# Dilated attention: values and transposed probabilities in high and low parts, loaded head by head

### What does this kernel compute?

```python
s = jnp.einsum("bhrnqd,bhrnkd->bhrnqk", qb, kb) * (dh ** -0.5)
s = jnp.where(valid, s + alibi, -jnp.inf)
m = jnp.max(s, axis=-1, keepdims=True)
e = jnp.exp(s - m)
l = jnp.sum(e, axis=-1, keepdims=True)
o = jnp.einsum("bhrnqk,bhrnkd->bhrnqd", e, vb) / l      # the product that is changed
lse = (m + jnp.log(l))[..., 0]
...
wts = jax.nn.softmax(jnp.stack(lses, axis=0), axis=0)
o = jnp.einsum("gbhs,gbhsd->bhsd", wts, jnp.stack(outs, axis=0))
```

### What was edited?

The values are evicted from the accumulator twice, by ScalarE as fp32r (high) and by VectorE as the difference (low), and stored as two parts beside each other for each head: 64 high columns, 64 low ones. ScalarE's copy of the transposed probabilities becomes the high part, and a new subtraction on VectorE, `pt_low`, makes the low part; both have a single buffer. A block of keys takes two fp32r products: high probabilities by high and low values (128 columns), and low probabilities by high values (64 columns, added onto the first 64). VectorE adds the two halves of the result when it takes the output. The values are loaded for one head at a time, so twice as often. The evictions of the values use two pairs of staging slots by turns instead of four single slots.

```diff
-KV_PARTS = [("c", 2, 1, "d"), ("r", 4, TT, "adad")]
+KV_PARTS = [("c", 2, 1, "d"), ("r", 4, TT, "dddd")]
...
-        v_dram = scratch("v_dram", (HALVES, TT, P, AH * AD))
+        v_dram = scratch("v_dram", (HALVES, TT, P, AH, 2, AD), F32R)
...
-        def pt_of(n):
-            return arena[:, 8 + n % 2, :]
+        pt_hi, pt_lo = arena_r[:, 8, :], arena_r[:, 9, :]
...
         def out_cols(n, a=0):
-            return slice(256 * (n % 2) + a * AD, 256 * (n % 2) + (a + 1) * AD)
+            return slice(256 * (n % 2) + 2 * a * AD, 256 * (n % 2) + 2 * (a + 1) * AD)
...  GpSimd, qkv_store and v_load
-                if n >= 8:
-                    pool.dma_start(v_dram[h][n - 8], v_slot(h, n - 8)).then_inc(slot_stored[n - 8], 16)
-                    return
                 for part in range(2):
-                    dst = (q_dram if n < 4 else k_dram)[h][part][n % 4]
-                    pool.dma_start(dst, qk_slot(h, n, part)).then_inc(slot_stored[2 * (n % 2) + part], 16)
+                    src = qk_slot(h, n, part)
+                    if n >= 8:
+                        dst, src = v_dram[h][n - 8][:, :, part, :], src.rearrange("p (h d) -> p h d", h=AH)
+                    else:
+                        dst = (q_dram if n < 4 else k_dram)[h][part][n % 4]
+                    pool.dma_start(dst, src).then_inc(slot_stored[2 * (n % 2) + part], 16)
...
-                        if u in (9, 17):
+                        if u > 4 and u % 4 == 1 and u // 4 + 1 < AH:
                             pool.wait_ge(attn["out_psum"], h * UNITS + u - 1)
-                            v_load(h, u // 8 + 1)
+                            v_load(h, u // 4 + 1)
...  TensorE, pv
-                            mm = pe.matmul(SB[3][:, out_cols(n, a)], pt_of(n)[:, (2 * a + c) * P:(2 * a + c + 1) * P], v,
-                                           start=(c == 0), stop=(c == len(values) - 1))
+                            keys = slice((2 * a + c) * P, (2 * a + c + 1) * P)
+                            pe.matmul(out, pt_hi[:, keys], v, start=(c == 0), stop=False)
+                            mm = pe.matmul(out[:, 0:AD], pt_lo[:, keys], v[:, 0:AD], start=False, stop=(c == len(values) - 1))
...  ScalarE, kv_in and pt_copy
-                rgroup(4, TT, sub, lambda tt: v_slot(h, tt), before=lambda tt: slot_free(act, h, tt, 4))
+                rgroup(4, TT, sub, lambda tt: qk_slot(h, 8 + tt, 0), high=v_hi_ok,
+                       before=lambda tt: slot_free(act, h, 2 * (tt % 2), 4 + tt // 2))
...
                     act.wait_ge(attn["pT_psum"], n + 1)
-                    act.activation(pt_of(n)[:, 0:m], SB[2][:, 0:m], ACT.Copy).then_inc(attn["pT_sbuf"], 1)
+                    if n:
+                        act.wait_ge(attn["out_psum"], n)
+                    act.activation(pt_hi[:, 0:m], SB[2][:, 0:m], ACT.Copy).then_inc(attn["pT_high"], 1)
...  VectorE, kv_in, fin (second half, then first half), pt_low and the tick
+                def low(tt, turn, val):
+                    dve.wait_ge(v_hi_ok, TT * h + tt + 1)
+                    slot_free(dve, h, 2 * (tt % 2) + 1, 4 + tt // 2)
+                    dve.tensor_tensor(qk_slot(h, 8 + tt, 1), A[turn % NBANK][:], qk_slot(h, 8 + tt, 0).bitcast(F32),
+                                      ALU.subtract).then_inc(acc_dve, 1)
...
-                        dve.tensor_copy(onat_of(hd // 2)[:, :, i, ch], both_parts).then_inc(attn["out_sbuf"], 1)
+                        dve.tensor_reduce(onat_of(hd // 2)[:, :, i, ch], sums, AXX, ALU.add).then_inc(attn["out_sbuf"], 1)
...
-                    dve.tensor_scalar(onat_of(hd // 2)[:, 0, i, ch], SB[3][:, out_cols(n)],
-                                      sm[:, 22, n % 4:n % 4 + 1], None, ALU.mult).then_inc(attn["out_sbuf"], 1)
+                    sums = SB[3][:, out_cols(n)].rearrange("p (b d) -> p d b", b=2)
+                    o = onat_of(hd // 2)[:, 0, i, ch]
+                    link(dve.tensor_reduce(o, sums, AXX, ALU.add))
+                    dve.tensor_scalar(o, o, sm[:, 22, n % 4:n % 4 + 1], None, ALU.mult).then_inc(attn["out_sbuf"], 1)
...
+                def pt_low(u):
+                    n = h * UNITS + u
+                    m = TOK if h else (u % TT + 1) * P
+                    dve.wait_ge(attn["pT_high"], n + 1)
+                    dve.tensor_tensor(pt_lo[:, 0:m], SB[2][:, 0:m], pt_hi[:, 0:m].bitcast(F32), ALU.subtract).then_inc(attn["pT_sbuf"], 1)
...
                         if u >= 1:
                             fin(u - 1)
+                        if 0 <= u < UNITS:
+                            pt_low(u)
```

More of the change, by code:

```diff
@@ L366, in hybrid_layer @@
         qk_hi_ok = sem("qk_hi_ok")
+        v_hi_ok = sem("v_hi_ok")
         slot_stored = [sem(f"slot_stored{k}") for k in range(4)]
@@ L385, in hybrid_layer @@
             "distance", "log_count", "qk_in0", "qk_in1", "v_in0", "v_in1", "bias_in0", "bias_in1", "scores", "max",
-            "neg_max", "probs", "pT_psum", "pT_sbuf", "out_psum", "out_sbuf", "outT_psum", "outT_sbuf",
+            "neg_max", "probs", "pT_psum", "pT_high", "pT_sbuf", "out_psum", "out_sbuf", "outT_psum", "outT_sbuf",
             "k_class", "stat_out", "stat_in", "merge_diff", "merge_exp", "out_merged", "outT_sum")}
@@ L459, in q_class, with v_ring @@
             return both_orders.rearrange("p b (r c) -> p b r c", r=TT)
-        def v_ring(h, p):
+        def v_ring(h, hd):
             if h == 0:
-                return cT[:, 7 + 4 * (p % 2), :].rearrange("p (c d) -> p c d", d=P)
-            return flat(cT[:, 6 + 4 * (p % 2):8 + 4 * (p % 2), :]).rearrange("p (c d) -> p c d", d=P)
+                return cT_r[:, 7 + 4 * (hd % 2), :].rearrange("p (c d) -> p c d", d=2 * AD)
+            return flat(cT_r[:, 6 + 4 * (hd % 2):8 + 4 * (hd % 2), :]).rearrange("p (c d) -> p c d", d=2 * AD)
         def bias_of(hd):
@@ L471, in prob_of, with vs_ring @@
             return arena[:, 4 + n % 2, :]
-        def pt_of(n):
-            return arena[:, 8 + n % 2, :]
+        pt_hi, pt_lo = arena_r[:, 8, :], arena_r[:, 9, :]
         def onat_of(p):
             return flat(arena[:, 12 + 2 * (p % 2):14 + 2 * (p % 2), :]).rearrange("p (a i d) -> p a i d", a=2, i=TT)
-        def vs_ring(p):
-            return flat(arena[:, 2 + 4 * (p % 2):4 + 4 * (p % 2), :]).rearrange("p (a r d) -> p a r d", a=2, r=TT)
+        def vs_ring(hd):
+            return flat(arena_r[:, 2 + 4 * (hd % 2):4 + 4 * (hd % 2), :]).rearrange("p (a r d) -> p a r d", a=2, r=TT)
         def strided(v):
@@ L499, in qk_slot @@
             return (stage_r, arena_r)[h][:, STAGING[h][2 * (n % 2) + part], :]
-        def v_slot(h, tt):
-            return (stage_of[0], arena)[h][:, STAGING[h][tt], :]
         def slot_free(eng, h, k, uses):
             if uses:
-                eng.wait_ge(slot_stored[k], 16 * (5 * h + uses))
+                eng.wait_ge(slot_stored[k], 16 * (6 * h + uses))
         def staged(eng, h):
             for k in range(4):
-                eng.wait_ge(slot_stored[k], 80 * (h + 1))
+                eng.wait_ge(slot_stored[k], 96 * (h + 1))
         block = ctx.enter_context(nc.Block())
@@ L778, in qk_load, with v_load @@
                         pool.dma_start(queries(h, hd, b)[rows, :], q_dram[h][(a + b) % 2][p][ch, :]).then_inc(s, 16)
-            def v_load(h, p):
-                s = attn["v_in0"] if p % 2 == 0 else attn["v_in1"]
+            def v_load(h, hd):
+                s = attn["v_in0"] if hd % 2 == 0 else attn["v_in1"]
                 for hh in range(h + 1):
                     first = TT - 1 if h and hh == 0 else 0
-                    pool.dma_start(v_ring(h, p)[:, hh * TT + first - (TT - 1) * h:(hh + 1) * TT - (TT - 1) * h, :],
-                                   v_dram[hh][first:, :, p * P:(p + 1) * P].rearrange("i p d -> p i d")).then_inc(s, 16)
+                    pool.dma_start(v_ring(h, hd)[:, hh * TT + first - (TT - 1) * h:(hh + 1) * TT - (TT - 1) * h, :],
+                                   v_dram[hh][first:, :, hd].rearrange("i p a d -> p i (a d)")).then_inc(s, 16)
                     if h:
-                        rows = v_dram[hh].rearrange("i p d -> (i p) d").rearrange("(c r) d -> c r d", r=TT)
-                        pool.dma_start(vs_ring(p)[:, hh, :, :], rows[:, :, p * P:(p + 1) * P]).then_inc(s, 16)
+                        rows = v_dram[hh].rearrange("i p h a d -> (i p) h (a d)").rearrange("(c r) h d -> c r h d", r=TT)
+                        pool.dma_start(vs_ring(hd)[:, hh, :, :], rows[:, :, hd, :]).then_inc(s, 16)
             def bias_load(h, hd):
@@ L1318, in pv @@
                     n = h * UNITS + u
-                    p = hd // 2
-                    ch = slice((hd % 2) * AD, (hd % 2 + 1) * AD)
                     if u >= 1:
@@ L1323, in pv @@
                     pe.wait_ge(attn["pT_sbuf"], n + 1)
-                    if u % 8 == 0:
-                        pe.wait_ge(attn["v_in0"] if p % 2 == 0 else attn["v_in1"], 32 * h + (64 if h else 16) * (p // 2 + 1))
+                    if i == 0:
```

(20 more changed lines are left out.)

### What does the profiler show before the change?

One profiled execution on the slowest core, in us unless ns is written; L12 is line 12 of the kernel. 1 busy time (PEld: TensorE's weight loads), 2 busy tenths in 40 slices (PEclk: granted clock), 3 DMA queues, 4 the chain that ended last, 5 costly groups with the idle time before them and its releaser, 6 DMA issues.

```text
span 2452.7 us, 31975 instructions
## 1 busy us (share of the span) xinstructions
PE 2419.0 (99%) x12800; PEld 2005.9 (82%) x12800; DVE 1239.4 (51%) x2012; ACT 962.9 (39%) x1503; POOL 442.5 (18%) x605
## 2 busy tenths in 40 slices
PE   8999999999999999999999999999999999999997
PEld 7888888888888888888888877888788888888886
DVE  6353334673555534468845475445453536433334
ACT  6332223432333224645434343487253434322222
POOL 1442000201222221122112242332020012100001
PEclk9999999999999999999999999999999999999998
DMA  7644333535322235344344341664343244533331
GB/s 218 195 153 130 95 95 98 161 92 166 95 61 69 70 103 145 114 166 127 87 119 140 93 127 60 166 144 103 123 130 110 86 146 163 172 95 103 95 95 69
DMA packets 333522, 293.04 MB, mean 119 GB/s; under 512 B 14528, under 2 KB 272832, under 8 KB 332864
## 3 DMA queue, kind: packets, MB, share of 16 engines
q1 hardware_dynamic: 297856, 204.56, 28.1%
q0 software_dynamic: 34336, 86.18, 11.6%
q10 hardware_dynamic: 1184, 0.27, 0.1%
HBM read 257.34 MB, written 33.62 MB: 119 GB/s over the span
## 4 chain that ended last, share of the span: by engine, by line
PE 96%; DVE 1%; ACT 1%; issue 1%; POOL 0%; DMA 0%; SPq 0%; DVEq 0%; ACTq 0%; POOLq 0%
PE acc L1066 18%; PE acc L1068 18%; PE acc L1067 18%; PE acc L1092 10%; PE acc L1094 10%; PE acc L1093 10%; PE side L1332 2%; PE side L1147 1%; PE side L1390 1%; PE side L1256 1%; PE side L1313 1%; PE side L1227 1%; PE side L1239 1%; PE side L1293 0%; PE side L1160 0%
## 5 line engine op out<-in xcount | busy, mean ns | idle before, releaser
L2051 DVE TENSOR_TENSOR w_lo<-w_raw,w_hi 128x1024 fp32r<-128x1024 f32 x384 | 474.1, 1235 | 526.1 <-ACT w_hi L1569 524.3
L1569 ACT ACTIVATE w_hi<-w_raw 128x1024 fp32r<-128x1024 f32 x384 | 405.8, 1057 | 557.4 <-PE acc L1094 314.6
L1066 PE MATMUL acc<-ha_hi,w_hi 128*128 128x512 f32 (+1 forms) x960 | 380.8, 397 | 0.0
L1066 PE MATMUL acc<-hb_hi,w_hi 128*128 128x512 f32 x960 | 373.6, 389 | 0.0
L1068 PE MATMUL acc<-hb_hi,w_lo 128*128 128x512 f32 x960 | 373.5, 389 | 0.0
L1067 PE MATMUL acc<-hb_lo,w_hi 128*128 128x512 f32 x960 | 373.4, 389 | 0.0
L1068 PE MATMUL acc<-ha_hi,w_lo 128*128 128x512 f32 (+1 forms) x960 | 368.6, 384 | 0.0
L1067 PE MATMUL acc<-ha_lo,w_hi 128*128 128x512 f32 (+1 forms) x960 | 367.7, 383 | 0.0
L1092 PE MATMUL acc<-w_hi,act_hi 128*128 128x512 f32 x688 | 273.8, 398 | 0.0
L1094 PE MATMUL acc<-w_lo,act_hi 128*128 128x512 f32 x688 | 268.4, 390 | 0.0
L1093 PE MATMUL acc<-w_hi,act_lo 128*128 128x512 f32 x688 | 268.1, 390 | 0.0
(11 more groups left out here) (405 smaller groups left out, 3378.3 us busy)
## 6 DMA issues: line engine op xcount, KB each, us to landing
w_raw<-in_ffn_w_gate SPq DMA_DIRECT2D x88, 512.0 KB, 3.7
w_raw<-in_ffn_w_up SPq DMA_DIRECT2D x88, 512.0 KB, 3.7
w_raw<-in_ffn_w_down SPq DMA_DIRECT2D x88, 512.0 KB, 3.4
w_raw<-in_w_in SPq DMA_DIRECT2D x56, 512.0 KB, 3.8
x_dram<-xbuf POOLq DMA_DIRECT2D x24, 512.0 KB, 3.0
xbuf<-x_dram POOLq DMA_DIRECT2D x24, 512.0 KB, 6.2
w_raw<-in_w_out SPq DMA_DIRECT2D x16, 512.0 KB, 3.5
w_raw<-in_mem_wq SPq DMA_DIRECT2D x16, 512.0 KB, 4.0
```

Source lines behind the costliest of these rows:

```text
L1066: pe.matmul(out, hi[:, k, 0:m], xh[:, k, 0:n], start=(k == 0), stop=False)
L1569: act.activation(w_hi[:, j % RING, :], w_raw[:, j % RING, :], ACT.Copy).then_inc(w_hi_ok, 1)
L2051: dve.tensor_tensor(w_lo[:, j % RING, :], w_raw[:, j % RING, :], w_hi[:, j % RING, :].bitcast(F32), ALU.subtract).then_inc(w_lo_ok, 1)
```

### How long did it take before?

| what | before |
|---|---|
| median of three runs | 2456.7 us (2456.24 to 2456.84) |
| the profiled execution's own time | 2454.38 us |
| its span | 2452.7 us |
| TensorE products, busy | 2419.0 us (99%) |
| VectorE, busy | 1239.4 us (51%) |
| ScalarE, busy | 962.9 us (39%) |
| GpSimd, busy | 442.5 us (18%) |
| chain that ended last, share of TensorE | 96% |
| granted TensorE clock, mean | 0.997 of full speed |
| value products (`pv`), first and last start | 936.4 and 1722.5 us: the first half's from 936.4 on, the second half's from 1583.8 on |

### What was expected?

The prediction took TensorE to set the end in the attention stretches, its transposes newly waiting for VectorE's subtraction. Its terms, 2 + 18 + 6 + 1 = 27 us of added time, led to 2483 us, range 2463 to 2508.

### Did it help?

The edit cost 0.83% of the run time.

The changed kernel takes 2476.4 us (2476.16 to 2476.65, four runs) where the kernel before took 2456.5 us beside it: 20.0 us slower, a ratio of 1.0083 with an interval of 1.0065 to 1.0100.

A forecast was written before the change was run, and what follows sets the result against it.

The forecast's parts named there:

- TensorE's own work: TensorE's value products and transposes: high products of 128 columns and low ones of 64 add about 2 us.
- The loop in the second half: Second-half attention: transposes also wait for VectorE's subtraction, stalling TensorE half a microsecond on average over 32 ticks, 18 us.
- The chain: Second half, scores' end to next transposes: maxima, output sum, subtraction on VectorE, then signalling, 2.35 us.
- 0.15 us of signalling: Last part of the second half's chain, after VectorE's subtraction: some 0.15 us.
- the half microsecond for each of 32 ticks: Second half: average TensorE stall, from 0.26 us behind nine-product sections and 0.95 behind six-product ones.
- The first half: First-half attention: smaller tiles and some longer sections, 32 ticks at 0.2 us of stall, 6 us.
- The term of 0.2 us a tick: First-half attention: TensorE's stall in each of 32 ticks, 0.2 us.
- The staging: Staging of the values: two slots instead of four may hold two evictions for a store, 1 us.
- The other side: Attention: sections mostly hide VectorE's chain, leaving TensorE's 2 us less trimmed gaps; 2456 us; same 0.08, faster 0.04.

### Why was the prediction right?

The forecast was 2483 us in a range of 2463 to 2508, slower by 26 us; 2476.4 us were measured, slower by 20.0. The direction and the mechanism held. The sizes of two terms were off in opposite directions (the second half's waits were forecast too high by 8 us, the first half's too low by 4), so that the total came within 7 us is in part luck.

**The main cause.** TensorE is busy almost all the time in the attention stretches. It does one tick of attention (transposes, value products, scores), then a section of projection products, then the next tick. Its next transposes now wait for a subtraction on VectorE that stands behind the maxima and the output's sum of the same tick. From the end of the scores to the next transposes this chain took 2.20 us in one tick of the second half (from 1713.98 to 1716.18 us of the trace after), while the shortest section of projection products holds 1.4 us. Over both halves TensorE's waits before transposes rose from 2.2 to 21.7 us, and that rise of 19.5 us is nearly the whole of the 21.8 us by which the profiled execution is longer; TensorE's own work with 1.4 and the staging with 1.0 make up the rest. In all 38 waits of over 0.1 us the transposes start 0.10 to 0.15 us after the subtraction ends. With the subtraction left out and all else of the change kept, the kernel took 4.0 us more than the kernel before instead of 20.0, and the waits were 4.9 us. A pass of the same size added alone to the kernel before, with its two buffers and plain products, cost 11.1 us and made 11.3 us of new waits. That the pass alone costs less than the change fits the longer output step that the change puts ahead of it (0.28 to 0.41 us in the second half); the shares of this and of the later copies were not measured by themselves.

**A path that the forecast did not have.** It took the queue on VectorE as what ends last. That holds for 32 of the 38 waits, 15.1 us together. In the other six, 6.5 us together with the longest of 2.7, ScalarE's copy came late behind its exponential, after a table load, and the subtraction only added its own time behind it. These waits stay when the order on VectorE is changed: with sum and subtraction ahead of the maxima, seven late copies made 10.1 of the 10.7 us of waits that were left.

**TensorE's own work, forecast at 2 us.** Transposes and value products together hold TensorE for 1.4 us longer: 23.9 to 25.0 us in the first half, 40.6 to 41.0 in the second (from each record's start to the next one's, so with 0.3 us of waits between them and with a spell at half clock). Four f32 value products took 0.81 us in a tick of the second half before (from 1686.31 to the scores at 1687.12), four pairs of fp32r products 0.89 in one after (1712.53 to 1713.42). The split is therefore no saving here. The Trainium skill, FP8 and Floating Point Precision, section TensorE Precision Notes, says that true FP32 takes four passes through the array; by that rule, and this is an estimate, 4 times 64 columns would give way to 128 and 64 columns of reduced products, which looks like a gain. This trace doesn't bear it out for products of 64 columns: an f32 one is two records of 0.10 us each, and the pair that replaces it takes 0.22.

**The loop in the second half, forecast at 18 us.** It came to 9.9 us more waits. The chain was sized well, 2.35 us against the 2.20 measured. Its last term, 0.15 us of signalling, had no row behind it; 0.10 to 0.15 were measured. What failed is the half microsecond for each of 32 ticks, as if every section had six or nine products. Nine ticks are followed by longer stretches of 12 to 32 products, which hide the chain almost fully; 21 waits are of 0.1 to 0.9 us, and one is of 2.7, in a tick that waited 1.5 us before the change too.

**The first half, forecast at 6 us.** It came to 9.6 us. The term of 0.2 us a tick was too small: after ten ticks with 12 products or more most sections are of six and nine products too, and 16 of 32 ticks wait, 0.64 us each. The smaller tiles shorten the subtraction to as little as 0.28 us, but the output step there has become a sum and a scaling, 0.29 and 0.25 us, in the place of one step of 0.28.

**The staging, forecast at 1 us.** The trace falls 1.0 us behind in the stretch that holds it. Of the copies of the values to DRAM the view by tile after says who waited for them (engine and tile: us, times):

```profile
  DVE stage_r L2212: 5.0, 2
  ACT stage_r L1631: 4.9, 2
```

Both engines stood still for some 5 us for a free slot in the first half, and TensorE lost only 1.0; what covered the rest was not measured.

**The other side.** The forecast allowed for 2456 us if the sections were mostly long enough to hide VectorE's chain. That holds for the long ones alone.

**The buffer.** A single buffer for the transposed probabilities was the strongest rival reading. The Trainium skill, Perfetto Trace Analysis, section Optimization Strategy, says that a gap that repeats on the engine that should be full can mean that too little SBUF or PSUM is there for the next tile. Here the gap repeats, but with the single buffer kept and the subtraction left out only 4.9 us of waits are left of 21.7; the buffer isn't the main cause. In the seven ticks that hold 4.7 of these 4.9 us the value products had ended 1.8 us or more before the copy began, so the buffer did not hold those copies. Whether it delays ScalarE earlier and has a share of the remaining 4.0 us in that way was not measured by itself.

**The order of VectorE's steps.** With the output's sum put behind the subtraction, and nothing else changed, the kernel stayed at 19.7 us over the kernel before: the waits before transposes fell to 13.1 us, and 4.4 us of new ones came up before the value products, which need that sum. With sum and subtraction ahead of the maxima the loss was 11.6 us.

### What carries over to other kernels?

When a step is added between an engine that is full and its next work, add up the whole chain on the helping engine, from the event that starts it to the signal, and set it against each section that is to hide it: the short sections pay and the long ones don't, so a mean misleads. A helper that is busy half the time can still be too slow, because its steps stand in a queue in that order; and when one step is moved forward, look at who waits for the step that was moved back. When the order is put right, look at what feeds the new step: here the late copies stayed. Splitting a narrow f32 product into reduced ones need not save anything on TensorE; measure the two forms at the width that is used.

### What did the runs show of the hardware that was not expected?

Each of the profiled executions before and after has one spell of 3.41 us ahead of its last stretch in which the granted clock is half (1.2 of 2.4 GHz), at different places. Before, it follows a gap of 2.24 us in TensorE's work after the attention; after, it follows the gap of 2.53 us before the transposes within it. The windows view of both (stretch and its length; busy us of each engine; PEclk, DMA share, GB/s), after first:

```profile
1619.80:1623.20 3.40, 3.40 (x13) 3.03 (x13) 1.32 (x7) 1.94 (x7) 1.76 (x3) 0.50 1.01 202
```

```profile
1747.00:1750.40 3.40, 3.40 (x9) 2.65 (x8) 2.30 (x3) 0.00 (x0) 0.19 (x1) 0.50 0.49 157
```

In such a spell the projection products stand 0.43 us apart instead of 0.23, so one costs about 1.6 us. As each execution has one, it doesn't explain the difference, but it moves 1.6 us into the second half's attention: part of its 12.6 us is given back behind it. A gap alone doesn't always bring such a spell: with the pass alone added to the kernel before, gaps of 1.78 and 2.23 us passed at the full clock. Ahead of their last stretch, that execution has no spell at half clock, the one with the subtraction left out has one, the one with sum and subtraction ahead of the maxima has two, and the one with the sum behind the subtraction has one of 6.83 us. So of a difference between two of these executions, 1.6 to some 3 us can be the clock's.
